# Split weights for nine gates and three queries, half of the position transform between the gates, and the half-step turn ahead of the channel transform

### Which function is being tuned?

```python
def fourier_mix(u):          # u: (B, S, 512), four groups of 128 channels
    ug = u.reshape(b, s, 4, 128)
    f = jnp.fft.fft2(ug, axes=(1, 3), norm="ortho").real
    return f.reshape(b, s, 512)

def hybrid_layer(x, ...):
    h = rms_norm(x, norm1_g)
    u_f, q, k, v, g = jnp.split(h @ w_in, [o1, o2, o3, o4], axis=-1)
    g = jax.nn.sigmoid(g.reshape(b, s, 2, 1024) + b_gate)
    a_branch = fourier_mix(u_f) @ w_fa
    n_branch = neighbourhood_attention(q, k, v, rpb) @ w_nb
    x = x + (g[:, :, 0] * a_branch + g[:, :, 1] * n_branch) @ w_out
    h2 = rms_norm(x, norm2_g)
    val, gate = jnp.split(depthwise_conv_seq(h2 @ w_up, conv_w, conv_b), 2, axis=-1)
    return x + (jax.nn.silu(gate) * val) @ w_down
```

### What was edited?

Units 7 to 18 (gates 7 to 15 and the three queries) are split into head and tail like the later ones. The gates' results go from PSUM through VectorE, with the norm's factor, and no longer through a copy by ScalarE. The position transform is done in two halves: token tiles 0 and 1 for 16 outputs between gates 11 to 15 (copied by ScalarE to `at_f`), tiles 2 and 3 behind the queries, with the two summed by VectorE; tile 3 reuses the room of tile 0. Half of the transform's tails go to GpSimd. The column sum of squares is reduced by VectorE before one product. The turn by half a step is made on `u` ahead of the channel transform, which then has one output of two products; the last query unit comes behind the projections. Token loads are ordered anew, and the tokens' squares go to a spare room.

```diff
-COUNTS = (("gate", 16), ("q", 3), ("q_last", 1), ("u", 4), ("fa", 4), ("v", 4), ("k", 4), ("nb", 4), ("out", 8),
+COUNTS = (("gate", 16), ("q", 3), ("u", 4), ("q_last", 1), ("fa", 4), ("v", 4), ("k", 4), ("nb", 4), ("out", 8),
           ("up", 2 * FK), ("down", FK))
 FIRST, UNITS = {}, 0
 for _name, _n in COUNTS:
     FIRST[_name] = UNITS
     UNITS += _n
 DFT_TILES = 2 * KD
-WHOLE = FIRST["q_last"]
+WHOLE = 7
...
+TAKEN = 3
+PARTS_AFTER = {11: range(0, 4), 12: range(4, 9), 13: range(9, 13), 14: range(13, 15), 15: range(15, 16)}
+JOBS = []
+for _s in range(FIRST["u"]):
+    JOBS.append(("unit", _s))
+    JOBS += [("part", _d) for _d in PARTS_AFTER.get(_s, ())]
...
-            comb = alloc(ctx, "comb", [P, NT, CLASSES, D])
-            chan_raw = alloc(ctx, "chan_raw", [P, 3, P])
-            chan = alloc(ctx, "chan", [P, 2, 3, P], F32R)
+            comb = alloc(ctx, "comb", [P, TAKEN, CLASSES, D])
+            at_f = alloc(ctx, "at_f", [P, DFT_TILES, HALO])
+            chan_raw = alloc(ctx, "chan_raw", [P, 2, P])
+            chan = alloc(ctx, "chan", [P, 2, 2, P], F32R)
...
-        TOKENS_AFTER = {1: (0, 1), 2: (2, 3), 3: (4, 5), 4: (6,), 5: (7,), 6: (8,), 7: (9, 10), 8: (11,), 9: (12,), 10: (13, 14),
-                        11: (15,)}
-        TABLES_AFTER = 14
-        SQUARES_AFTER = {0: (3,), 1: (4, 5), 2: (6,), 3: (7,), 4: (8,), 5: (9, 10), 6: (11,), 7: (12,), 8: (13, 14), 9: (15,)}
-        ROOT_AFTER, SCALE_AFTER, SPLIT_AFTER = (0, 3, 6, 9), (1, 4, 7, 10), 14
-        WINDOW_AFTER = (range(0, 2), range(2, 4), range(4, 5), range(5, KD))
+        TOKENS_AFTER = {1: (0,), 2: (1, 2), 3: (3, 4), 5: (5,), 6: (6,), 7: (7,), 8: (8,), 10: (9,), 12: (10,), 13: (11,),
+                        14: (12, 13), 15: (14, 15)}
+        TABLES_AFTER = 11
+        WINDOW_AFTER = (range(0, 1), range(1, 2), range(2, 3), range(3, KD))
...
+            return JOBS.index((kind, n)) % 4
+        def wait_bank(engine, kind, n):
+            before = JOBS.index((kind, n)) - 4
+            if before >= 0:
+                kind, n = JOBS[before]
+                if kind == "part":
+                    engine.wait_ge(part_done, n + 1)
+                elif n < 2 * KD:
+                    engine.wait_ge(gate_lin, n + 1)
+                else:
+                    engine.wait_ge(q_f, 3 * (n - FIRST["q"] + 1))
...
+            def dft_tail(d):
+                cs, m = divmod(d, KD)
+                pool.wait_ge(at_head, d + 1)
+                G.tensor_tensor(in_order(at[:, 1, cs, m]), part_of(d), in_order(f32(at[:, 0, cs, m])),
+                                ALU.subtract).then_inc(at_tail_pool, 1)
+            for s in range(WHOLE, FIRST["u"] + RING):
+                w_tails(s)
             channel_tails()
-            for s in range(WHOLE, FIRST["nb"]):
+            for d in range(1, DFT_TILES, 2):
+                dft_tail(d)
+            for s in range(FIRST["u"] + RING, FIRST["nb"]):
...
+            dve.wait_ge(sq_done, 1)
+            V.tensor_reduce(tmp[:, 0], sq_c.rearrange("p k t -> p t k"), AX.X, ALU.add).then_inc(sumsq_in, 1)
+            dve.wait_ge(hc_head, 1)
+            V.tensor_tensor(hc[:, 1], xg[:, :, :], f32(hc[:, 0]), ALU.subtract).then_inc(hc_tail, 1)
...
             def gate_linear(m):
-                dve.wait_ge(gate_raw, m + 1)
-                V.tensor_tensor(gate[:, m], gate[:, m], rstd_c[:, :], ALU.mult).then_inc(gate_lin, 1)
+                dve.wait_ge(unit_done, FIRST["gate"] + m + 1)
+                if m == 0:
+                    dve.wait_ge(xg_done, KD)
+                V.tensor_tensor(gate[:, m], ps[:, job_bank("unit", FIRST["gate"] + m), 0:HALO], rstd_c[:, :],
+                                ALU.mult).then_inc(gate_lin, 1)
...
             def rotate(g):
-                dve.wait_ge(chan_mm, 2 * g + 2)
-                b0 = 4 + 2 * (g % 2)
-                after(V.tensor_tensor(rt[:, 0], ps[:, b0, 0:HALO], rot[:, 0], ALU.mult))
-                after(V.tensor_tensor(rt[:, 1], ps[:, b0 + 1, 0:HALO], rot[:, 1], ALU.mult))
-                V.tensor_tensor(rt[:, 2], rt[:, 0], rt[:, 1], ALU.add).then_inc(fn_f, 1)
+                cosine, sine = (ps[:, tile_bank("u", 2 * g + cs), 0:HALO] for cs in range(2))
+                dve.wait_ge(u_mm, g + 1)
+                V.tensor_tensor(rt[:, 0], cosine, rot[:, 1], ALU.mult)
+                after(V.tensor_tensor(cosine, cosine, rot[:, 0], ALU.mult))
+                dve.wait_ge(unit_done, FIRST["u"] + g + 1)
+                V.tensor_tensor(rt[:, 1], sine, rot[:, 1], ALU.mult)
+                after(V.tensor_tensor(sine, sine, rot[:, 0], ALU.mult))
+                V.tensor_tensor(cosine, cosine, rt[:, 1], ALU.add).then_inc(b_turned, 1)
+                V.tensor_tensor(sine, sine, rt[:, 0], ALU.subtract).then_inc(b_turned, 1)
...
+            def fnet_tail(g):
                 dve.wait_ge(fn_head, g + 1)
-                V.tensor_tensor(fn[:, 1, g], rt[:, 2], f32(fn[:, 0, g]), ALU.subtract).then_inc(fn_tail, 1)
+                V.tensor_tensor(fn[:, 1, g], ps[:, 4 + g % 2, 0:HALO], f32(fn[:, 0, g]), ALU.subtract).then_inc(fn_tail, 1)
...
+            def dft_sum(d):
+                m = d % KD
+                dve.wait_ge(dft_mm, d + 1)
+                dve.wait_ge(part_done, d + 1)
+                V.scalar_tensor_tensor(summed(d), classes_out(dft_bank(d)), g1[:, m:m + 1], part_of(d), ALU.mult,
+                                       ALU.add).then_inc(at_sum, 1)
             def dft_tail(d):
-                m, cs = divmod(d, 2)
+                cs, m = divmod(d, KD)
                 dve.wait_ge(at_head, d + 1)
-                V.scalar_tensor_tensor(in_order(at[:, 1, cs, m]), dft_out(d), g1[:, m:m + 1], in_order(f32(at[:, 0, cs, m])),
-                                       ALU.mult, ALU.subtract).then_inc(at_tail, 1)
-            dve.wait_ge(hc_head, 1)
-            V.tensor_tensor(hc[:, 1], xg[:, :, :], f32(hc[:, 0]), ALU.subtract).then_inc(hc_tail, 1)
+                V.tensor_tensor(in_order(at[:, 1, cs, m]), summed(d), in_order(f32(at[:, 0, cs, m])),
+                                ALU.subtract).then_inc(at_tail, 1)
+            gate_linear(0)
+            gate_linear(1)
+            gate_linear(2)
+            norm_tile(0)
+            gate_linear(3)
+            fold(0, 0)
+            gate_linear(4)
+            fold(0, 1)
+            gate_linear(5)
...
+            def part_copy(d):
+                m = d % KD
+                act.wait_ge(part_mm, d + 1)
+                nc.scalar.activation(part_of(d), classes_out(job_bank("part", d)), ACT.Copy,
+                                     scale=g1[:, m:m + 1]).then_inc(part_done, 1)
+            tile_square(0)
+            act.wait_ge(xg_done, KD)
+            nc.scalar.activation(hc[:, 0], xg[:, :, :], ACT.Copy).then_inc(hc_head, 1)
+            tile_square(1)
+            tile_square(2)
+            square_root(N_OWN, tmp[:, 2], tmp[:, 1])
+            tile_square(3)
+            tile_square(4)
+            tile_root(0)
...
+            def gate_unit(m):
+                s = FIRST["gate"] + m
+                dst = ps[:, job_bank("unit", s), 0:HALO]
+                wait_bank(pe, "unit", s)
+                if s < WHOLE:
+                    whole(s, dst)
+                    return
+                left = unit(s)
+                if s == WHOLE:
+                    pe.wait_ge(hc_tail, 1)
+                three(dst, left, lambda z, k: hc[:, z, k], range(KD)).then_inc(unit_done, 1)
+            def query(m):
+                s = query_unit(m)
+                left = unit(s)
+                if s < FIRST["u"]:
+                    wait_bank(pe, "unit", s)
+                    bank = job_bank("unit", s)
+                else:
+                    bank = tile_bank("q", m)
+                three(ps[:, bank, 0:HALO], left, lambda z, k: hc[:, z, k], range(KD)).then_inc(unit_done, 1)
+            def classes(bank, d, tiles):
+                cs, m = divmod(d, KD)
+                for r in range(2):
+                    for n in tiles:
+                        ins = mm(ps[:, bank, r * HALF_K:(r + 1) * HALF_K],
+                                 comb[:, n % TAKEN, 2 * cs + r, m * P:(m + 1) * P], position_table(tab)[:, n, 2 * cs + r],
+                                 start=n == tiles[0], stop=n == tiles[-1], skip_group_check=True)
+                return ins
+            def first_tiles(d):
+                if d == 0:
+                    pe.wait_ge(tab_in, 16)
+                    pe.wait_ge(combined, 8)
+                wait_bank(pe, "part", d)
+                classes(job_bank("part", d), d, (0, 1)).then_inc(part_mm, 1)
+            def last_tiles(d):
+                if d == 0:
+                    pe.wait_ge(mean_done, N_TILE + NT)
+                    pe.wait_ge(combined, 4 * NT - 2)
+                elif d == 2:
+                    pe.wait_ge(combined, 4 * NT)
+                if d >= 4:
+                    if d % 2:
+                        pe.wait_ge(at_sum, d - 3)
+                    else:
```

(140 more changed lines are left out.)

162 lines of the change are left out of this document (67 added, 95 removed).

### Where does the old version spend its time?

One profiled execution on the slowest core, in us unless ns is written; L12 is line 12 of the kernel. 1 busy time (PEld: TensorE's weight loads), 2 busy tenths in 40 slices (PEclk: granted clock), 3 DMA queues, 4 the chain that ended last, 5 costly groups with the idle time before them and its releaser, 6 DMA issues.

```text
span 538.1 us, 8769 instructions; the slowest of 8 cores (516.9 to 538.1 us)
## 1 busy us (share of the span) xinstructions
PE 505.3 (94%) x3482; PEld 478.1 (89%) x3482; DVE 263.2 (49%) x588; ACT 265.9 (49%) x463; POOL 245.4 (46%) x116
## 2 busy tenths in 40 slices
PE   1997999999998999999899899899999999999993
PEld 1886888999998999998699898899999999999993
DVE  0376790123478495324676632755556556500025
ACT  3755541322455623214576466566666666633343
POOL 0000001300331713143642577688888888788840
PEclk9998888888887888999999999999999999999998
DMA  7988763302721411110543444366655655556522
GB/s 229 270 202 268 283 235 123 114 1 69 258 86 53 157 40 55 63 40 0 147 108 136 154 160 157 119 191 186 197 183 183 197 175 180 195 160 196 192 79 79
DMA packets 23944, 79.64 MB, mean 148 GB/s; under 512 B 2880, under 2 KB 6368, under 8 KB 23520
## 3 DMA queue, kind: packets, MB, share of 16 engines
q1 hardware_dynamic: 23904, 79.09, 46.5%
HBM read 78.03 MB, written 1.05 MB: 147 GB/s over the span
## 4 chain that ended last, share of the span: by engine, by line
PE 78%; DMA 9%; DVE 6%; ACT 3%; POOL 2%; issue 1%; SPq 0%; DVEq 0%; ACTq 0%
PE psum L1169 51%; PE psum L1193 8%; PE psum L1468 7%; PE psum L1230 6%; DMA w_raw<-in_weights 3%; DMA st<-in_x_all 3%; PE psum L1368 3%; POOL w L472 2%; DMA gates<-in_x_own 2%; ACT w L909 1%; PE psum L1358 1%; DMA bias<-in_bias 1%; PE psum L1316 1%; PE psum L1184 0%; DVE psum L565 0%
## 5 line engine op out<-in xcount | busy, mean ns | idle before, releaser
L472 POOL TENSOR_TENSOR w<-w_raw,w 128x1024 fp32r<-128x1024 f32 x94 | 225.3, 2402 | 184.8 <-ACT w L909 184.6
L909 ACT ACTIVATE w<-w_raw 128x1024 fp32r<-128x1024 f32 x95 | 100.6, 1060 | 111.6 <-PE psum L1169 50.5
L1169 PE MATMUL psum<-h,w 128*128 128x258 f32 x1056 | 127.0, 282 | 1.5 <-POOL w L472 1.5
L1169 PEld LDWEIGHTS psum<-h,w 128*128 128x128 f32 x1056 | 126.6, 189 | 1.8 <-POOL w L472 1.7
L1193 PE MATMUL psum<-xg,w_raw 128*128 128x258 f32 x304 | 77.7, 423 | 14.8 <-ACT xg L936 11.0
L1193 PEld LDWEIGHTS psum<-xg,w_raw 128*128 128x128 f32 x304 | 64.5, 213 | 27.4 <-issue 16.0
L1468 PE MATMUL psum<-hid,w 128*128 128x256 f32 x528 | 62.2, 280 | 1.5 <-POOL w L472 0.8
L1468 PEld LDWEIGHTS psum<-hid,w 128*128 128x128 f32 x528 | 61.5, 189 | 2.1 <-POOL w L472 1.2
L1169 PE MATMUL psum<-hc,w 128*128 128x258 f32 (+1 forms) x408 | 54.9, 293 | 0.0
L1169 PEld LDWEIGHTS psum<-hc,w 128*128 128x128 f32 x408 | 52.8, 198 | 1.3 <-issue 0.5
L1169 PE MATMUL psum<-ho,w 128*128 128x480 f32 x192 | 45.4, 395 | 0.0
(11 more groups left out here) (170 smaller groups left out, 586.9 us busy)
## 6 DMA issues: line engine op xcount, KB each, us to landing
w_raw<-in_weights SPq DMA_DIRECT2D x114, 512.0 KB, 4.1
st<-in_x_all SPq DMA_DIRECT2D x16, 512.0 KB, 9.6
bias<-in_bias SPq DMA_DIRECT2D x16, 220.0 KB, 2.9
comb<-in_x_outer SPq DMA_DIRECT2D x1, 1920.0 KB, 9.2
tab<-in_tab SPq DMA_DIRECT2D x1, 1040.0 KB, 8.4
gates<-in_x_own SPq DMA_DIRECT2D x2, 516.0 KB, 9.1
x<-in_x_own SPq DMA_DIRECT2D x1, 1032.0 KB, 5.1
out_y<-y SPq DMA_DIRECT2D x4, 256.0 KB, 2.5
```

Of the source, the lines that this page charges most:

```text
L472: G.tensor_tensor(place(s, 1), source(s), f32(place(s, 0)), ALU.subtract).then_inc(w_tail, 1)
L909: nc.scalar.activation(place(s, 0), source(s), ACT.Copy).then_inc(w_head, 1)
L1169: last = mm(dst, left(x, k), right(z, k), start=start and n == 0 and (x, z) == SPLIT[0], stop=stop and n == len(ks) - 1 and (x, z) == SPLI ...
```

### How long did it take before?

| | |
|---|---|
| time, median of 2 | 538.49 us (537.32 to 539.65) |
| the profiled execution's own time | 540.21 us |
| its span on the slowest core (core 3) | 538.1 us |
| spans of cores 0 to 7 | 524.9, 516.9, 531.3, 538.1, 518.1, 523.4, 536.8, 536.2 |
| mean granted TensorE clock of cores 0 to 7 | 0.983, 0.993, 0.935, 0.934, 0.987, 0.984, 0.934, 0.934 |

### Faster or slower?

The kernel now needs 1.5% less time.

The changed kernel takes 532.96 us (median of 11) beside 540.54 us (median of 10) for the kernel before on the same chips: ratio 0.985, 95% interval 0.9817 to 0.9883. That is 7.6 us less where 13.5 us were forecast. The profiled execution took 535.47 us, its slowest core (core 6) 533.7 us; cores 0 to 7 span 523.0, 525.9, 532.8, 526.1, 525.1, 532.0, 533.7 and 527.0 us.

A forecast was written before the change was run, and what follows sets the result against it. TensorE was taken to bound the kernel where the change acts; gains of about 20 us (12, 3.5, about 3, and 1 or 2) less 6 us given back were to end near 525 us, between 517 and 535.

The forecast's parts named there:

- the class that was given a chance of 0.31: Whole kernel: time within 2% of the kernel before, chance 0.31; faster by over 2% had 0.62, slower 0.07.
- Twelve units split: Nine gates and three queries: 4.26 us in full float32 becomes 3.24 us as three fp32r products, about 12 us gained.
- The channel stage: Channel transform: loses one of two products, 4 x 1.77/2 = 3.5 us gained.
- TensorE as the bound of the whole stretch: TensorE runs unbroken until after 160 us except a wait at 40 to 54 us, so removed work shortens the end directly.
- The column sum: Column sum of squares on TensorE (3.65 us): becomes one product, about 3 us gained.
- the later token loads: Half the position transform between gates lets last tokens load later, giving back 1 or 2 of 3 us of waiting.
- Given back in the front: Losses from twelve more GpSimd tails, VectorE emptying the gates' banks and the norm's late root: 6 us in all.
- the norm's root: Unit 4: the root comes behind three token squares, so the unit waits some 2 us.
- GpSimd did keep pace: Twelve more weight tails at 2.40 us each, under a unit's 3.24 us: should keep pace, little slack in units 7 to 11.
- The strongest way to the other side: Gates' banks released one fold late by in-order VectorE, 16 x 1.28 = 20 us; kernel ends at 541 us.

### Why was the prediction right in its range and direction, and where it missed?

The prediction was 525 us, between 517 and 535, a gain of 13.5 us. Measured were 532.96 us beside 540.54 us, a gain of 7.6 us (ratio 0.985), within 2% and so in the class that was given a chance of 0.31. The main cause of the gain is the split of twelve units: with them back in whole float32 nothing of it was left (core mean 524.0 us, 522.7 us for the kernel before, 517.9 us for the changed one). The main cause of its being short is the new channel stage, which was forecast to save 3.5 us and alone in the kernel before cost 3.8 us. The range held because it was wide; of the gains that were added up only the split came in, and the forecast price of it is that of one clock level.

"Core mean" below is the mean span of all cores whose granted TensorE clock stayed high (above 0.955), several executions together; differences under 2 us between two such means are not told apart.

- **Twelve units split, forecast 12 us: the mechanism was right, and the size holds at the lower clock only.** With these units back in whole float32 and all else as changed the kernel took as long as the kernel before (ratio 1.003, core mean 524.0 us beside 517.9 us with the split). A unit goes from 4.29 us (12.88/3) to 3.29 us (9.87/3) at a granted clock of 0.81, 12 us for twelve, but from 3.54 us to 2.96 us at 1.00, 7 us for twelve. The forecast priced the unit at the clock of the core that happened to be slowest. In the first comparison every profiled core of the changed kernel had the lower clock for some 160 us and the gain was 7.6 us; on another chip, in executions where all cores kept the full clock, it was 5.7 us (531.3 to 525.6 us in the mean), and 4.8 us in the core mean.

- **The channel stage, forecast 3.5 us faster: this step failed.** Its products did halve (1.77 to 0.97 us a group), but put alone into the kernel before the stage made it 3.8 us slower in the core mean, and in the two profiles the stretch from the end of the position transform to the first window product of the values went from 55.6 to 59.0 us. The turn by half a step now lies between the projection and the channel product, six VectorE operations of 0.42 us on the way to it, behind window work that waits for ScalarE. ScalarE in turn waits for the last projection's weights, which are loaded behind the outer tokens (6.65 us until 137.74 us). TensorE pays with waits of 3.10 and 2.91 us ahead of the second and fourth channel transform. Loading the outer tokens one unit later and doing the window work one group later took 3.8 us off the changed kernel (core mean 517.9 to 514.1 us) and left 1.2 us of these waits on the slowest core. That stretch then took 53.0 us, 2.0 us less than on the full-clock cores of the profile before (55.0, another chip). The forecast counted the products that go and not what the longer chain of small operations then stands behind.

- **The window work moved back, not priced at all.** Five outer tiles in place of three are now split by VectorE between the last branch operand and the branch product's results: TensorE waits 2.2 to 4.7 us for it (L757) ahead of the second half of the branch product, where the kernel before waited 0.3 us or nothing for the gates, but 0.7 to 1.9 us for the last branch operand. With the last query back ahead of the projections this wait shrank to 1.0 us or less and the one for the split u grew to 5.2 to 8.1 us. No run takes it away alone, so its net cost is read from the waits and not shown.

- **TensorE as the bound of the whole stretch: this step failed in the first 50 us.** The column sum went from 3.65 to 0.70 us, forecast as 3 us gained. TensorE then reached unit 4 before its weights had landed and waited up to 3.9 us a core, so the seventh unit ended at 45.2 us in the profile after and at 41.3 us in that of before, partly by the clock (43.3 us at full clock on another chip). The transfers bound this stretch, as they did before, and a shorter TensorE only met them sooner. Nor did the later token loads, forecast to give back 1 or 2 us, shorten the waits: between 20 and 119 us TensorE waited about 4.6 us a core in the profile before, 4.5 us in the profile after, and 8.2 us at full clock on another chip. On one chip the kernel with all of the change but the split had a core mean of 524.9 us and the one with the new channel stage alone 525.4 us, so everything else that was changed is worth 0.5 us together, within the noise.

- **Given back in the front, forecast 6 us: the new waits are of about that size, from another cause.** Unit 4 did wait some 2 us in the profile after (2.36 us), but for its weights and not for the norm's root. GpSimd did keep pace (2.40 us a tail, idle 5.3 us ahead of the one that TensorE waited longest for). The waits for its tails, 2.1 to 5.4 us a core, go back to ScalarE's heads, which start late: the first, on most cores, because its own weights land late (at 48.08 us where the wait was 4.6 us, behind a token that is loaded ahead of them), the second because it stands in order behind a token's square and scaling. They take the place of the waits for weights of before, so the sum of the waits hardly changed in the profiles (4.6 and 4.5 us) and was some 3.6 us more at full clock (8.2 us).

- **The strongest way to the other side did not come:** gates one fold late, 16 x 1.28 us. TensorE waited at most 1.4 us in all for VectorE's gates, since four banks in turn cover more than one fold.

- **What a wait costs beyond itself, not in the sum.** On a core of the changed kernel at full clock the granted clock was 0.50, which is 1.2 GHz, after a wait of 4.6 us, and a split unit took 5.00 us for 2.96 us; three waits of 4.6 to 4.7 us there cost 1.6 to 2.7 us each on top. At the 0.81 level shorter waits did it too. On core 6 of the profile after the waits of 2.36, 2.30, 2.91 and 2.60 us were each followed by work at 0.50, which took 1.3 to 1.5 us longer than work of the same size without it; the wait of 3.10 us ahead of the second channel transform was not. The same 48 products behind the 3.10 us wait and behind the 2.91 us wait:

```profile
146.61 6.57 PE L1316 MATMUL psum<-at,w 128*128 128x258 f32 x48
```

```profile
161.01 7.88 PE L1316 MATMUL psum<-fn,w 128*128 128x258 f32 x48
```

```profile
160.00:170.00 10.00, 8.79 (x54) 8.58 (x54) 7.88 (x14) 8.82 (x16) 4.73 (x2) 0.71 0.32 106
```

The last row is the engine window that the slow ones ran in, its mean clock third from the end. Between 20 and 200 us the cores spent 5.1 us in the mean at 0.50 in the profile before and 11.5 us in the profile after, so part of what the changed kernel gave back is this. The Trainium skill says in "TensorE: Matmul & The Clock Gate", in its Part 1 on the HAM clock gate, that the array falls to 1.2 GHz when idle and is released again by activity. The traces agree, in that it falls at a wait and comes back in the work that follows, though not at every wait (3.10 us).

### What carries over to other kernels?

When work is taken from the engine that binds, ask for each stretch which transfer or in-order neighbour it meets next: the gain counts only until then. A step that moves small operations onto the way between two products is priced by all that stands ahead of them in their engine's order, transfers behind which that engine waits included, not by the products it saves. Price TensorE's work at both granted clocks that the cores show, since the slowest core's clock may be another one in the next execution, and price a wait of TensorE with the slow work behind it.

### What did the runs show of the hardware that had not been expected?

The granted clock falls to 0.81 on pairs of cores, or four, six or eight at once, and which ones differs between executions of one kernel. In the profile of before cores 2, 3, 6 and 7 had a mean clock of 0.93 and 0, 1, 4 and 5 of 0.98 to 0.99; in the changed kernel's first profile all eight had 0.93, from about 20 to 180 us; on another chip three of its executions had none, and one took 573.8 us with a mean clock of 0.80 to 0.83 on four cores. Where a profile has it, it lasted about 160 us, and on core 3 of before it rose again in the middle of unbroken work (at 216 us, TensorE busy for 10.00 of the 10 us from 210 to 220). What brings it is not shown. The Trainium skill, in Part 1 of "TensorE: Matmul & The Clock Gate", tells of a peak-current limiter that takes a whole die to 13/16 of the clock once a third core of it runs dense matmuls. 13/16 is the 0.81 of these rows, but here two cores of a die had it while the other two kept 1.00 between 80 and 140 us, so by the measurement it need not take the die as a whole.

A VectorE operation with two inputs in SBUF is drawn out when GpSimd works on SBUF: in the changed kernel's channel stage the same subtraction of 128x480 took 0.70 us with GpSimd idle, and 1.55 us, later 2.72 us, when it started under a weight tail. VectorE and GpSimd in the changed kernel with all cores at the full clock, core 5:

```profile
140.61 1.55 DVE L726 SCALAR_TENSOR_TENSOR ho<-comb,vecs,ho 128x480 fp32r<-128x480 f32 x1 [1.79 <-ACT ho L1139]
```

```profile
139.27 2.38 POOL L512 TENSOR_TENSOR w<-w_raw,w 128x1024 fp32r<-128x1024 f32 x1 [4.83 <-ACT w L1012]
```

The tail ended at 141.65 us, the subtraction 0.5 us after it; the one of 2.72 us, too, ended 0.5 us after its tails. The Trainium skill's "SBUF — State Buffer" tells, in "Who interferes with whom", of a port pair that the two engines hold in turn, the loser blocked; the rows agree.
